# The last key tile of a forgetting head, in four weight units of four row blocks instead of two of eight

## The chip, the cores and the metric

The kernel runs on the 8 cores of one Trainium2 chip, each with its own copy of the program. Each core computes 64 of the 512 tokens' outputs and reads all the weights itself; the cores exchange nothing. The metric is the device time of the slowest core, in microseconds. Three runs of the kernel before gave 508.15, 508.28 and 510.34, so the median is 508.28 us.

## The reference

One layer of a hybrid decoder. A modulated norm of the tokens is projected to a wide set of columns. Those feed three groups: a short gated convolution, a forgetting attention with 6 heads (FoX), and a sparse attention with 6 heads. The three results are concatenated, projected by `w_out`, normalised again and added to the input.

```
h = _rms_norm(x, pre_norm) * (1 + scale) + shift      # scale, shift, gate from c @ w_ada
proj = h @ w_in                                        # all query, key, value, gate columns
cum = cumsum(log_sigmoid(f_logit + b_f))               # forgetting attention
sc = q @ k * HEAD_DIM ** -0.5 + cum_q - cum_k, causal
y_f = softmax(sc) @ v
y = concat(y_conv * silu(z_a), y_f * silu(z_f), y_nsa * silu(z_n)) @ w_out
x = x + gate * _rms_norm(y, post_norm)
```

Every core needs the keys of all 512 tokens for each forgetting head: for head i that is `h @ w_in[:, 128 columns]`, a 128x512 tile of keys, summed over 16 row blocks of 128 rows. It is computed to nearly full 32-bit accuracy from two halves of each operand (`hi`, and `lo`, the rest), with three matmuls for each row block.

## The kernel before

All weights come through one stream in DRAM, cut into units by `load_order` (before the program is built). A unit is one DMA from SyncE's queue into one slot of a ring of 12 buffers, `w_raw` (`NRAW = 12`). A slot holds up to 1024 columns of 128 partitions, 512 KB. Unit u can be requested when unit u - 12 has been used up (`unit_used`, counted by TensorE). The units come in a fixed order, and every engine walks the same list.

The list is written by `weave`, which spreads several lists of units over each other: each gets positions (i + 0.5) / length, times a factor. The factor of the key tile is `KF_OVER`. Numbers below with a w count the weight units in that list, in the order in which TensorE uses them.

The last stretch, from w174 on, is what the change touches. It holds 32 units `out`, each half of one row block of `w_out`, and the units `tile` of the only key tile not computed before, that of head 5 (`kf 5`; the keys of heads 0 to 4 come early in the kernel). An `out` unit is two matmuls of 512 columns with the 64 own tokens as weights (the trace has 4 records for it, since each 32-bit matmul is recorded as two). A `tile` unit of eight row blocks is 24 matmuls (L596 to L598) into bank 4.

Two kinds of units differ in how they are prepared. An `out` unit goes straight from its slot to TensorE. A `tile` unit is split: ScalarE writes the `hi` half (L935, `hi_half`), VectorE subtracts to get `lo` (L1122, `lo_half`), into one of four `hi` buffers (`NSPLIT = 4`). `ISSUE` says behind which weight unit these two steps stand in ScalarE's and VectorE's order: up to 5 units ahead (`LOOK`), and as soon as the `hi` buffer is free.

Between the units stand tasks, by a table (`plan_tasks`) that gives each a weight unit after which it runs, on every engine. In the last stretch these are: the last own panel's copy out of bank 4 (`own_stage`, L1043), its transpose (`own_turn`, L765), the logarithms of the forget gates (`logf`) and their cumulated sums (`cum`, L798, then ScalarE L1074 and VectorE L1406), and three forgetting jobs of two heads each: `score` (L817 to L819), the softmax on VectorE and ScalarE, `turn` (L840), `mix` (L871) and `mix_turn` (L887). The third job needs the key tile of head 5. The first `out` unit over rows of a forgetting pair needs that pair's `mixed`. Bank 4 is used by the own panels too, so the first `tile` unit waits for the last `own_stage`.

Of the kernel before, what the change touches and what calls it, by code (L numbers as in the profile page):

```python
# [31 lines left out]
P = 128  # L32
D = 2048
S = 512
KT = D // P
# [110 lines left out]
OUT_ORDER = [*range(CT), *range(CT + HF, KT), *range(CT, CT + HF)]  # L146

OUT_SPLIT = KT - 4
KF_OVER, GATES_END = 0.4, 0.6


def weave(*lists, last_over=1.0, over=None):

    over = over or [1.0] * (len(lists) - 1) + [last_over]
    spots = [((i + 0.5) / len(l) * over[n], n, item) for n, l in enumerate(lists) for i, item in enumerate(l)]
    return [item for _, _, item in sorted(spots, key=lambda s: s[:2])]


def load_order():

    units = []

    def early(step):
        return [("early", (e,), (k1 - k0) * P) for e, (at, _, k0, k1) in enumerate(EARLY) if at == step]

    def gate(a, b):
        return [("ada", (2 * KT + t // 2, t % 2), HALF) for t in range(a, b)]

    for k in range(KT):
        units += [("ada", (n, half), HALF) for half in range(2) for n in (KT + k, k)]  # L170
        units += [("first", (k,), FIRST_W)] + early(k)
    units += weave(gate(0, GATES_TAIL), early(KT))

    def tile(name, i):
        return [("tile", (name, i, k, 8), 8 * P) for k in (0, 8)]

    def panel(b):
        n, step = sum(w for _, w, _ in PANELS[b]), PANEL_STEP[b]
        return [("panel", (b, k, step, n), step * n) for k in range(0, KT, step)]

    def own(j):
        n = OWN_PANELS[j][1]
        step = 4 if n <= 256 else 2
        return [("own", (j, k, step, n), step * n) for k in range(0, KT, step)]

    units += panel(0)[:1]
    units += weave(panel(0)[1:], [("cmp", (q,), 4 * CMP_HID) for q in range(16)],
                   [u for j in range(QN_LAST + 1) for u in own(j)], gate(GATES_TAIL, GATES_A))
    units += spread_own(weave(panel(1) + panel(2), [u for j in range(QN_LAST + 1, NOP) for u in own(j)],
                              gate(GATES_A, GATES_B), last_over=GATES_OVER))  # L190
    units += weave([("out", (i, half), HALF) for i in range(OUT_SPLIT) for half in range(2)],
                   [u for i in range(KF_EARLY, HF) for u in tile("kf", i)], gate(GATES_B, 2 * KT),
                   over=[1.0, KF_OVER, GATES_END])
    units += [("out", (i, half), HALF) for half in range(2) for i in range(OUT_SPLIT, KT)]
    return units


def spread_own(units):

    units = list(units)  # L200
    for n in range(len(units)):
        if units[n][0] == "own" and units[n][1][1] == 0:
            before = [u for u in range(n) if units[u][0] == "own"]
            between = units[before[-1] + 1:n] if before else units[:n]
            if not any(u[0] == "panel" for u in between):
                later = [u for u in range(n, len(units)) if units[u][0] == "panel"]
                if later:
                    units.insert(n, units.pop(later[0]))
    return units
# [1360 lines left out]
```

## Time and profile before

| | |
|---|---|
| median of three runs | 508.28 us (508.15 to 510.34) |
| the profiled execution | 509.0 us, span of its slowest core (core 3) 506.7 us |
| spans of the 8 cores | 497.2 to 506.7 us; even cores up to 498.9, odd ones from 503.7 |
| TensorE matmul, weight load | 464.4 us (92%), 309.8 us (61%) |
| VectorE, ScalarE, GpSimd | 302.2 us (60%), 163.2 us (32%), 115.1 us (23%) |
| DMA | 151.33 MB, mean 299 GB/s |
| granted TensorE clock, mean over the span | 0.986 on core 3 |

Times in the rows are microseconds from the start of the span of the core named, which is core 3 unless another is. A matmul's row in the timeline gives its start and its duration; since matmuls overlap, what one costs in a run of them is the distance from start to start.

### The profile page before, as it was taken

Reading aid. Unit: us, or ns where it says so; the run is one execution under the profiler, and the core shown is the slowest. Engines: PE = TensorE matmul, PEld = TensorE weight load, DVE = VectorE, ACT = ScalarE, POOL = GpSimd, SP = SyncE. Lnnn points to the kernel's source line nnn. Section 1 sums busy time; section 2 is a strip of 40 time slices with the busy share of each in tenths; the row PEclk is TensorE's granted clock in tenths of the full one; section 3 lists DMA queues with packets and bytes.
Section 4 is the critical chain, followed back from the end, with each engine's and each line's share of the span. In section 5 each row is a group of like instructions: output and inputs, shape, how many; then the busy total and the mean of one; then the engine's idle time right before and its main releaser. Section 6 shows DMA issues by size and latency. Waiting matters only on the chain.

```text
span 506.7 us, 6082 instructions; the slowest of 8 cores (497.2 to 506.7 us)
## 1 busy us (share of the span) xinstructions
PE 464.4 (92%) x2296; PEld 309.8 (61%) x2296; DVE 302.2 (60%) x478; ACT 163.2 (32%) x269; POOL 115.1 (23%) x55
## 2 busy tenths in 40 slices
PE   0866998999998999799999999989999999999995
PEld 0454786877776887466555666666555575765341
DVE  1889999898799847112333378996746644221112
ACT  3661435443433341002111325553122221132112
POOL 0046687764797860000000000000000000000000
PEclk9989899999999999989999999999999999999998
DMA  8999999999999967999999999999999999997893
GB/s 216 323 331 334 302 271 336 284 305 274 305 311 312 310 203 183 292 341 321 314 341 337 302 289 324 333 324 327 312 304 331 339 313 306 342 316 235 238 358 109
DMA packets 47175, 151.33 MB, mean 299 GB/s; under 512 B 5493, under 2 KB 6533, under 8 KB 46636
## 3 DMA queue, kind: packets, MB, share of 16 engines
q1 hardware_dynamic: 46924, 150.68, 93.7%
q8 instruction: 18, 0.29, 0.2%
q10 hardware_dynamic: 192, 0.27, 0.1%
q14 instruction: 9, 0.07, 0.0%
q0 software_dynamic: 32, 0.01, 0.0%
HBM read 150.39 MB, written 0.55 MB: 298 GB/s over the span
## 4 chain that ended last, share of the span: by engine, by line
PE 60%; DMA 14%; DVE 11%; issue 6%; POOL 3%; SPq 3%; ACT 2%; DVEq 0%; ACTq 0%
DMA w_raw<-stream 13%; PE bank L731 11%; PE bank L596 11%; PE bank L597 9%; PE bank L598 9%; DVE w_raw L1176 8%; PE bank L752 6%; PE bank L742 2%; DVE w_lo L1122 2%; POOL w_lo L1442 2%; DMA rel<-rel_bias 2%; PE bank L641 1%; PE bank L607 1%; SPq L571 1%; POOL h_lo L1447 1%
## 5 line engine op out<-in xcount | busy, mean ns | idle before, releaser
L935 ACT ACTIVATE w_hi<-w_raw 128x512 fp32r<-128x512 f32 (+6 forms) x92 | 73.2, 798 | 175.5 <-DMA w_raw<-stream 161.6
L1122 DVE TENSOR_TENSOR w_lo<-w_raw,w_hi 128x512 fp32r<-128x512 f32 (+2 forms) x58 | 49.3, 857 | 80.5 <-ACT w_hi L935 80.1
L1442 POOL TENSOR_TENSOR w_lo<-w_raw,w_hi 128x896 fp32r<-128x896 f32 (+7 forms) x34 | 84.0, 2476 | 37.1 <-ACT w_hi L935 37.1
L596 PE MATMUL bank<-w_hi,h_hi 128*128 128x512 f32 (+1 forms) x192 | 73.0, 380 | 1.9 <-DVE w_lo L1122 1.9
L597 PE MATMUL bank<-w_lo,h_hi 128*128 128x512 f32 (+1 forms) x192 | 68.8, 359 | 0.0
L598 PE MATMUL bank<-w_hi,h_lo 128*128 128x512 f32 (+1 forms) x192 | 68.7, 358 | 0.0
L731 PE MATMUL bank<-w_raw,xo_mix 128*64 128x512 f32 (+2 forms) x288 | 66.2, 561 | 1.1 <-DMA w_raw<-stream 1.1
L596 PEld LDWEIGHTS bank<-w_hi,h_hi 128*128 128x128 f32 x192 | 36.4, 190 | 27.8 <-issue 18.8
L596 PE MATMUL bank<-h_hi,w_hi 128*128 128x512 f32 x112 | 44.6, 398 | 3.8 <-POOL w_lo L1442 2.0
L598 PE MATMUL bank<-h_hi,w_lo 128*128 128x512 f32 x112 | 43.7, 390 | 0.0
L597 PE MATMUL bank<-h_lo,w_hi 128*128 128x512 f32 x112 | 43.7, 390 | 0.0
L641 PE MATMUL bank<-h_hi,w_hi 128*128 128x512 f32 x112 | 30.6, 415 | 11.1 <-ACT h_hi L988 11.1
L598 PEld LDWEIGHTS bank<-w_hi,h_lo 128*128 128x128 f32 x192 | 36.5, 190 | 5.6
L597 PEld LDWEIGHTS bank<-w_lo,h_hi 128*128 128x128 f32 x192 | 36.4, 190 | 4.5 <-issue 0.2
L1447 POOL TENSOR_TENSOR h_lo<-x_mix,h_hi 128x512 fp32r<-128x512 f32 x16 | 30.6, 1912 | 24.2 <-ACT x_mix L992 24.2
L1176 DVE CUSTOM_DVE_ANT_0 w_raw<-w_raw,c_bc,cols 128x1024 f32<-128x1024 f32 x16 | 33.1, 2067 | 4.9 <-DMA w_raw<-stream 4.9
L1176 DVE CUSTOM_DVE_ANT_0 w_raw<-w_raw,c_bc,half_sh 128x1024 f32<-128x1024 f32 x16 | 35.7, 2231 | 0.0
L1176 DVE CUSTOM_DVE_ANT_0 w_raw<-w_raw,c_bc,b 128x1024 f32<-128x1024 f32 x16 | 30.0, 1875 | 6.5 <-DMA w_raw<-stream 6.5
L1176 DVE CUSTOM_DVE_ANT_0 w_raw<-w_raw,c_bc,half_sc 128x1024 f32<-128x1024 f32 x16 | 32.7, 2044 | 0.0
L641 PEld LDWEIGHTS bank<-h_hi,w_hi 128*128 128x128 f32 x112 | 21.5, 196 | 17.4 <-ACT h_hi L988 8.9
L731 PEld LDWEIGHTS bank<-w_raw,xo_mix 128*64 128x64 f32 x288 | 17.0, 136 | 22.8 <-issue 17.0
L752 PE MATMUL bank<-w_raw,zs 128*64 128x512 f32 x128 | 30.8, 602 | 0.0
(203 smaller groups left out, 600.2 us busy)
## 6 DMA issues: line engine op xcount, KB each, us to landing
w_raw<-stream SPq DMA_DIRECT2D x224, 512.0 KB, 9.6
w_raw<-stream SPq DMA_DIRECT2D x34, 256.0 KB, 9.7
w_raw<-stream SPq DMA_DIRECT2D x18, 448.0 KB, 10.1
x_sb<-x SPq DMA_DIRECT2D x4, 1024.0 KB, 12.2
w_raw<-stream SPq DMA_DIRECT2D x7, 384.0 KB, 6.0
w_raw<-stream SPq DMA_DIRECT2D x8, 274.0 KB, 8.3
w_raw<-stream SPq DMA_DIRECT2D x8, 262.0 KB, 8.5
bias_t<-t_rows SPq DMA_DIRECT2D x6, 128.0 KB, 6.5
```

The costliest lines, as they stand in the source:

```text
L596: pe.matmul(dst, a_hi, b_hi, start=first, stop=False)
L597: pe.matmul(dst, a_hi, b_lo, start=False, stop=False)
L598: return pe.matmul(dst, a_lo, b_hi, start=False, stop=last)
L641: pe.matmul(bank[m][:, :], hi[:, cs[m]], h_hi[:, k, :], start=k == 0, stop=False)
L731: mm = pe.matmul(dst[rows, 0:n], xo_mix[:, k, 0:OWN], raw(w)[:, ws], start=k < 2, stop=k >= KT - 2)
L742: mm = pe.matmul(bank[6 - a][rows, w1 * CMP_HID:(w1 + 1) * CMP_HID], tokens, raw(w)[:, cs], start=r < 2, stop=r >= CMP_STRIDE - 2)
L752: mm = pe.matmul(bank[half][n * OWN:(n + 1) * OWN, :], zs[:, m, :], raw(w)[:, n * S:(n + 1) * S], start=i == 0, stop=i == KT - 1)
L935: act.activation(split(w)[0], raw(w), ACT.Copy).then_inc(hi_done, 1)
L1122: dve.tensor_tensor(lo, raw(w), hi.bitcast(F32), ALU.subtract).then_inc(lo_done, 1)
L1176: dve.tensor_tensor_reduce(src, src, c_bc[:, half * HALF:(half + 1) * HALF], scale, mid[:, i:i + 1] if half else bias, ALU.mult, ALU.add, ...
L1442: pool.tensor_tensor(lo, raw(w), hi.bitcast(F32), ALU.subtract).then_inc(pool_lo, 1)
L1447: pool.tensor_tensor(h_lo[:, k, :], x_mix[:, k % 2, :], h_hi[:, k, :].bitcast(F32), ALU.subtract).then_inc(h_ready, 1)
```

## The change

The `tile` units hold four row blocks (12 matmuls, 256 KB) in place of eight (24 matmuls, 512 KB), so the key tile of head 5 has four units in place of two. The factor of its places goes from 0.4 to 0.35.

```diff
 OUT_SPLIT = KT - 4
-KF_OVER, GATES_END = 0.4, 0.6
+KF_OVER, GATES_END = 0.35, 0.6
+
+TILE_STEP = 4
...
     def tile(name, i):
-        return [("tile", (name, i, k, 8), 8 * P) for k in (0, 8)]
+        return [("tile", (name, i, k, TILE_STEP), TILE_STEP * P) for k in range(0, KT, TILE_STEP)]
```

The units come out so. Before: two `out`, tile, five `out` (w177 to w181), tile (w182), then the other 25 `out` without a break by a tile. After: one `out` (w174), tile (w175), two `out`, tile (w178), two `out`, tile (w181), two `out`, tile (w184), then the other 25 `out`. The tasks keep their weight-unit numbers: `own_turn` at w176, `cum` at w179, the first forgetting job's `score` at w180, the second's at w186, the third's at w192. The changed kernel has two weight units more, w209 being the last in place of w207. Everything ahead of w174 is computed in the same order; only the splitting of the tile's units, which is done ahead, stands at other places there. The lines of the changed kernel are numbered two higher.

On TensorE, from the last own panel (L731) to the cumulated sums (L798). L752 is an `out` unit's two matmuls, L596 to L598 the tile's three per row block, L765 the last own panel's transposes. Before:

```order
L731 MATMUL bank<-w_raw,xo_mix 64x256 x4
L752 MATMUL bank<-w_raw,zs 64x512 x4
L596 MATMUL bank<-h_hi,w_hi 128x512
L597 MATMUL bank<-h_lo,w_hi 128x512
L598 MATMUL bank<-h_hi,w_lo 128x512
...
L765 MATMUL bank<-cst,staged 128x128 x2
L752 MATMUL bank<-w_raw,zs 64x512 x6
L798 MATMUL bank<-cst,fl 6x128 x10
```

After (lines two higher):

```order
L733 MATMUL bank<-w_raw,xo_mix 64x256 x4
L754 MATMUL bank<-w_raw,zs 64x512 x2
L598 MATMUL bank<-h_hi,w_hi 128x512
...
L754 MATMUL bank<-w_raw,zs 64x512 x2
L767 MATMUL bank<-cst,staged 128x128 x2
L754 MATMUL bank<-w_raw,zs 64x512 x2
L598 MATMUL bank<-h_hi,w_hi 128x512
...
L754 MATMUL bank<-w_raw,zs 64x512 x2
L800 MATMUL bank<-cst,fl 6x128 x10
```

Where the dots stand, a tile unit goes on: 24 matmuls in all before, 12 after. Before, the sums have five `out` units and one tile unit of 24 ahead of them; after, four `out` units and two tile units of 12.

On ScalarE, from the copy of the second half of the last value panel (L1059) on. L935 writes `hi` of a tile unit, L1043 is `own_stage`, L1069 and L1071 belong to `logf`, L1074 to `cum`. Before:

```order
L935 ACTIVATE w_hi<-w_raw 128x1024
L1059 ACTIVATE vals<-bank 128x262 x2
L1043 ACTIVATE staged<-bank 128x256
L1069 ACTIVATE fe<-fe 128x24
L1071 ACT_TABLE_LOAD
L1071 ACTIVATE fe<-fe,one_c 128x24
L935 ACTIVATE w_hi<-w_raw 128x1024
L1074 ACTIVATE cum_T<-bank 6x512
```

After (lines two higher):

```order
L937 ACTIVATE w_hi<-w_raw 128x512
L1061 ACTIVATE vals<-bank 128x262 x2
L937 ACTIVATE w_hi<-w_raw 128x512
L1045 ACTIVATE staged<-bank 128x256
L1071 ACTIVATE fe<-fe 128x24
L1073 ACT_TABLE_LOAD
L1073 ACTIVATE fe<-fe,one_c 128x24
L937 ACTIVATE w_hi<-w_raw 128x512 x2
L1076 ACTIVATE cum_T<-bank 6x512
```

The `hi` half of the second tile unit now stands ahead of `own_stage` and of the whole `logf` chain, and two more halves stand ahead of the copy of the sums. VectorE's order changes in the same way with the `lo` halves.

## Rows read from the trace of the kernel before

**Rows 1.** Spans and mean granted clock of two cores.

```profile
core 0: 497.2 us, clock 0.988
core 3: 506.7 us, clock 0.986
```

**Rows 2.** Chain that ended last: start, us, what; from the last stretch.

```profile
456.69 2.29 PE bank L798 x20
459.01 0.60 ACT cum_T L1074
...
460.45 1.08 PE bank L817 x4
...
493.75 6.18 PE bank L752 x28
499.95 0.70 ACT y_sq_out L1028 x2
```

**Rows 3.** Windows: from:to, length, busy us (records) by engine, clock, DMA share, GB/s.

```profile
400.00:440.00 40.00, 39.65 (x257) 26.31 (x258) 15.81 (x36) 8.66 (x17) 0.00 (x0) 1.00 0.99 323
446.00:463.00 17.00, 16.53 (x82) 8.64 (x80) 4.32 (x14) 5.03 (x7) 0.00 (x0) 1.00 0.94 320
463.00:469.00 6.00, 6.00 (x28) 4.59 (x28) 0.87 (x5) 0.88 (x3) 0.00 (x0) 1.00 0.47 129
469.00:475.00 6.00, 6.00 (x28) 2.00 (x28) 0.08 (x1) 1.14 (x2) 0.00 (x0) 1.00 0.80 231
475.00:495.00 20.00, 20.00 (x127) 8.25 (x125) 3.61 (x13) 3.43 (x9) 0.00 (x0) 1.00 1.01 327
```

**Rows 4.** Timeline of TensorE: start, duration, what; around both tile units.

```profile
446.12 1.94 PE L752 MATMUL bank<-w_raw,zs 128*64 128x512 f32 x8
447.99 0.50 PE L596 MATMUL bank<-h_hi,w_hi 128*128 128x512 f32 x1
448.33 0.39 PE L597 MATMUL bank<-h_lo,w_hi 128*128 128x512 f32 x1
...
453.58 0.38 PE L765 MATMUL bank<-cst,staged 128*128 128x128 f32 x2
...
461.80 0.39 PE L819 MATMUL bank<-cum_T,head_rows 6*128 6x512 f32 x1
462.12 1.08 PE L752 MATMUL bank<-w_raw,zs 128*64 128x512 f32 x4
463.13 0.50 PE L596 MATMUL bank<-h_hi,w_hi 128*128 128x512 f32 x1
...
468.83 1.08 PE L752 MATMUL bank<-w_raw,zs 128*64 128x512 f32 x4
```

**Rows 5.** Timeline of ScalarE: two splits' spacing, and the last own panel's copy.

```profile
416.28 0.64 ACT L935 ACTIVATE w_hi<-w_raw 128x524 fp32r<-128x524 f32 x1 [3.94 <-DMA w_raw<-stream]
416.82 0.58 ACT L1043 ACTIVATE staged<-bank 128x512 f32<-128x512 f32 x1
...
445.20 0.67 ACT L1059 ACTIVATE vals<-bank 128x262 f32<-128x262 f32 x2 [6.19 <-PE bank L598]
446.23 0.38 ACT L1043 ACTIVATE staged<-bank 128x256 f32<-128x256 f32 x1 [0.35 <-PE bank L731]
```

**Rows 6.** Timeline of VectorE: the last step of the forget gates' logarithms.

```profile
448.93 0.17 DVE L1403 TENSOR_TENSOR fl<-fl,fe 128x24 f32<-128x24 f32 x1
```

**Rows 7.** DMA issues by size, whole span: count, KB each, us to landing.

```profile
w_raw<-stream SPq DMA_DIRECT2D x224, 512.0 KB, 9.6
w_raw<-stream SPq DMA_DIRECT2D x34, 256.0 KB, 9.7
```

**Rows 8.** Stream requests from 440 us on, and the last one's time to landing.

```profile
L555 SPq DMA_DIRECT2D w_raw<-stream x26: 327/328/609, 440.5 to 487.6; - x26
...
w_raw<-stream SPq DMA_DIRECT2D x1, 512.0 KB, 10.5
```

**Rows 9.** Timeline of TensorE, last block: core 3, then core 0.

```profile
493.68 6.23 PE L752 MATMUL bank<-w_raw,zs 128*64 128x512 f32 x28
...
483.66 6.59 PE L752 MATMUL bank<-w_raw,zs 128*64 128x512 f32 x28
```

## The prediction

> **What bounds the kernel now.** I read the spans of the cores first. Core 3 needs 506.7 us and core 0 497.2 [rows 1], so only what happens on the slow cores counts; an effect on core 0 alone has 9.5 us to spare. Then the chain that ended last. From the first `out` units to the end it stays on TensorE, with one detour: the sums (L798) at 456.69, ScalarE and VectorE taking them over from 459.01, and the first score (L817) at 460.45 [rows 2]. The chain's last block is 28 `out` records in 6.18 us, and only then the closing steps from 499.95 [rows 2].
>
> The windows say the same. TensorE is busy 16.53 of 17.00 us between 446 and 463, and all of the 6, 6 and 20 us after that [rows 3]. The missing 0.47 is the wait for the sums. So in the stretch that the change touches the slow core has no waits for weights at all: it is a string of matmuls, and a new order of the same matmuls can only win what TensorE waits for. That is 0.47 us, and the change doesn't touch it: after it the sums still have one `out` unit between them and the score.
>
> The DMA engines tell another story in the same windows. Their share is 0.94, then 0.47 between 463 and 469, then 0.80, then 1.01 up to 495 [rows 3]. The hole lies where the second tile unit runs, 463.13 to 468.83 [rows 4]: it frees no slot for 5.7 us, and the ring of 12 is full. This hole is what a finer cut would fill. Whether that is worth anything depends on who is late at the end. The last stream request goes out at 487.6 and lands 10.5 us later, at 498.1 [rows 8]. The last block starts at 493.68 and its 28 records take 6.16 us with steps of about 0.215 (worked out below), so the last four start near 493.68 + 0.15 + 24 x 0.215 = 499.0 [rows 9]. The weights are 0.9 us early. Core 0's same block took 6.59 against 6.23 [rows 9], so there TensorE did wait 0.36 us for weights, but that core ends 9.5 us before the slowest.
>
> **The change, part by part.** The number of matmuls stays the same, and so do the bytes. What changes on TensorE is how often it goes from one kind of matmul to another.
>
> First the price of a block of `out` units. Eight records take 447.99 - 446.12 = 1.87 us, four take 463.13 - 462.12 = 1.01 [rows 4]. That is (1.87 - 1.01) / 4 = 0.215 for each record and 1.01 - 4 x 0.215 = 0.15 for each block. Before there are 16 blocks of `out` units, after there are 18 (w174, w176, w177, w179, w180, w182 and w183 together, w185, then the same eleven as before): +2 x 0.15 = +0.30.
>
> Second, the way into a tile. Its first matmul takes 448.33 - 447.99 = 0.34 us to the next start. The other 23 take (453.58 - 448.33) / 23 = 0.228 [rows 4]. So entering costs 0.11. From an `out` unit it happens twice before and three times after: +0.11. The fourth entry comes straight from the score's last matmul. That one takes 462.12 - 461.80 = 0.32 until an `out` unit follows [rows 4]; with a tile behind it I take 0.23, as inside the tile: -0.09. I take its entry as free, since score and tile have the same shape; the other end is 0.11 more.
>
> Third, the way out. The first tile, left for a transpose, took 453.58 - 447.99 = 5.59. The second, left for an `out` unit, took 468.83 - 463.13 = 5.70 [rows 4]. Leaving for an `out` unit costs 0.11, once before and four times after: +0.33.
>
> Sum on TensorE: 0.30 + 0.11 - 0.09 + 0.33 = +0.65 us, all of it on the chain, since nothing else is late there. Its bounds: 0.3 if only the blocks count and the tile's edges vanish in overlap, 0.8 if the fourth entry costs as well.
>
> Now the waits that could be new.
> The first tile unit waits for `own_stage`, since it uses the same bank. It comes at about 446.12 + 1.01 = 447.1, where it came at 447.99 [rows 4]. On ScalarE the `hi` half of the second tile unit now stands between the value copies, which end at 445.87, and the stage. The nearest row is a half of 524 columns, after which the next instruction starts 0.54 later (416.28 to 416.82). So the stage starts at 446.4 rather than 446.23 and ends at 446.8, 0.3 us before it is needed [rows 5]. Cost nothing, if that unit has landed; if it were late, the tile would be late with it, and `own_turn` and the gates' logarithms behind it on ScalarE.
> The logarithms end on VectorE at 448.93 + 0.17 = 449.1 [rows 6]; one `hi` and one `lo` half ahead of them push this by some 1.1 us, to 450.2. TensorE comes to the sums after four `out` units and two tile units, at about 456.3 where it was 456.69 [rows 2]. 6 us of cover, nothing.
> The `lo` halves of the third and fourth unit are wanted at 461.5 and 466, and are made from weights requested before 446; nothing.
> ScalarE's copy of the sums has two `hi` halves ahead of it, not one, both of which can be done by 452; nothing.
> The third job needs the finished key tile after w191, the tile ends at w184: nothing.
>
> Then the ring. Every unit behind the last tile unit is a full `out` unit. When the last tile unit is done, 12 units further on can be requested, and 13 are left unrequested in both kernels (u291 to u303 before, u293 to u305 after). By the sum the last tile unit ends at 468.83 before and near 469.3 after. In both cases the DMA queue is nearly empty then: before, by the hole; after, because at 459.7 to 464.4 a shorter hole stays and three requests near 464.4, 465.4 and 466.3 can't fill more than it. So the last landings stay where they were, within 0.5 us, while their use moves 0.65 us later. Ahead of that point the smaller units leave 1 MB less in the ring, two `out` units more to be fetched after 447, at 512 KB and 320 GB/s [rows 3] 1.6 us each or 3.3 in all. The idle time of the DMA engines from 446 to 475 is 17 x 0.06 + 6 x 0.53 + 6 x 0.20 = 5.4 us [rows 3], which covers it.
>
> The trace says that smaller requests are no worse for the slot's user: 34 of 256 KB landed after 9.7 us, 224 of 512 KB after 9.6 [rows 7], and the stretch from 400 to 440, with units of 262 KB among full ones, ran at 323 GB/s [rows 3]. The queue is deep, so the fixed part of one request lies under the others.
> The Trainium skill speaks against smaller transfers (DMA: Bandwidth & Descriptors, sections "Anatomy of one DMA" and "Bandwidth"): about 2.0 us of each DMA is fixed, and DMAs should be batched to 1 MiB or more. Taken one after the other, two DMAs more would be an estimated 4 us of queue time by that page. The two medians in the trace don't agree with it for a queue that is always full, since half the bytes did not land sooner and cost no rate.
>
> Sum: the profiled execution took 509.0 us, 506.7 of span and 2.3 around it. The change makes it 509.65. That execution was 0.7 above the median of the runs, 508.28, so the forecast is 508.28 + 0.65 = 508.9 us.
>
> **The rivals.**
> A, the hole in the DMA is worth something. If in the timed runs the slow cores end on weights, as core 0 does with its 0.36 us [rows 9], filling the hole of 6 x 0.53 = 3.2 us brings up to 3.2 - 0.65 = 2.5 us: 505.7. For it: DMA share 1.01 from 475 to 495 and a margin of only 0.9 us. Against it: TensorE's busy time is full in every window behind 463, so the profiled core had nothing to give, and the count of 13 unrequested units says that the hole's end doesn't move the last landings.
> B, the ring holds fewer bytes, and the end becomes late (the slower side). The 3.3 us of fetching moved behind 447 don't fit into the idle time, because it lies in pieces ahead of releases, and the last unit lands up to 3.3 us later. It decides from the point where the last landing comes after its use, 0.9 + 0.65 = 1.55 us: up to +1.75, together 508.9 + 1.75 = 510.7. With a fixed cost for two requests as large as one unit's 1.6 us each it is 3.2 more, 513.9. For it: the small margin. Against it: 5.4 us idle, and the equal count of units left.
> C, the `hi` half in front of `own_stage` is late. It pushes the first tile by up to that half's 0.64 us [rows 5], less the 0.3 of cover: 508.9 + 0.35 = 509.2. For it: its unit is requested only a few units ahead. Against it: in the row ScalarE starts each such half as the weights land and had been idle 3.94 us before, so the weights are what sets it, and here it stands later than these.
>
> **How the numbers follow.** The forecast gets 0.74, A 0.08, B 0.12, C 0.06. A change of less than 0.5% (2.5 us) can't be told from none by a measurement of this kernel. The forecast and C lie inside, and so does most of A's reach and half of B's. That gives faster 0.07, same 0.82, slower 0.11. The range of the forecast alone is 508.28 + 0.3 to 508.28 + 0.8 with the spread of the runs (508.15 to 510.34) about it. To hold 8 in 10 I let it reach half of A's gain down, to 507.3, and B's first value up, to 510.8.
>
> **What would show it.** In the changed trace: 18 blocks of `out` records, the same 128 records in all; 12-matmul tile units of 2.8 to 2.9 us; the stretch from the first `out` record to the last block's end at 54.4 us instead of 499.93 - 446.12 = 53.8; TensorE's only wait there again near 0.47 for the sums; the DMA share between 463 and 469 well above 0.47 and the time unchanged all the same. A wait of TensorE on weights in the last block of a slow core would show B, a first tile more than 0.1 us after the `out` unit ahead of it C. The prediction is wrong if the slow cores' time in that stretch shrinks by more than 0.5 us or grows by more than 1.5, or if the stretch ahead of w174, which the change leaves alone, comes out different by more than the spread of the runs.

## The result and the profile after

The changed kernel ran 22 times beside 22 runs of the kernel before. Its median was 510.48 us against 508.29. These medians contain runs in which the cores of one die had a lower clock; the comparison leaves those out and gives a ratio of 1.003, with a 95% interval of 1.0018 to 1.0043. That is +1.5 us, between +0.9 and +2.2. Forecast were +0.65 us (508.9, range 507.3 to 510.8), and that a change of this size could not be told from none. The sign and the place were right. The size was too small, since the interval begins above 0.65, and it is clear of 1, so a change of 0.3% could be told after all.

The profiled execution of the changed kernel took 508.54 us, half a microsecond less than the one of the kernel before, and its slowest core is another one:

```profile
core 0: 505.2 us, clock 0.988
core 5: 506.1 us, clock 0.988
```

So the spans alone, beside [rows 1], say nothing about a change of one or two microseconds. Which cores are late differs from execution to execution, and it is decided before w174. What can be compared is the length of a stretch on a core that waits for nothing. I take the stretch from the start of the first `out` record to the start of the first closing matmul (L924, in the changed kernel L926). Before, it ends on core 3 with this row:

```profile
499.84 0.38 PE L924 MATMUL bank<-y_sq,cst 128*128 128x1 f32 x2
```

That makes 499.84 - 446.12 = 53.7 us, and it is 53.7 on five of the other cores as well. After, on core 5, TensorE's timeline has these rows (start, duration, what):

```profile
444.27 1.08 PE L754 MATMUL bank<-w_raw,zs 128*64 128x512 f32 x4
445.27 0.50 PE L598 MATMUL bank<-h_hi,w_hi 128*128 128x512 f32 x1
448.26 1.08 PE L754 MATMUL bank<-w_raw,zs 128*64 128x512 f32 x4
...
450.65 0.50 PE L598 MATMUL bank<-h_hi,w_hi 128*128 128x512 f32 x1
453.61 1.08 PE L754 MATMUL bank<-w_raw,zs 128*64 128x512 f32 x4
...
459.79 0.39 PE L821 MATMUL bank<-cum_T,head_rows 6*128 6x512 f32 x1
460.11 0.50 PE L598 MATMUL bank<-h_hi,w_hi 128*128 128x512 f32 x1
460.91 0.39 PE L598 MATMUL bank<-h_hi,w_hi 128*128 128x512 f32 x1
461.59 0.39 PE L598 MATMUL bank<-h_hi,w_hi 128*128 128x512 f32 x1
463.04 1.94 PE L754 MATMUL bank<-w_raw,zs 128*64 128x512 f32 x8
464.91 0.50 PE L598 MATMUL bank<-h_hi,w_hi 128*128 128x512 f32 x1
467.89 1.08 PE L754 MATMUL bank<-w_raw,zs 128*64 128x512 f32 x4
...
491.02 7.95 PE L754 MATMUL bank<-w_raw,zs 128*64 128x512 f32 x36
498.90 0.38 PE L926 MATMUL bank<-y_sq,cst 128*128 128x1 f32 x2
```

The stretch is 498.90 - 444.27 = 54.6 us, +0.9. The four tile units take 2.99, 2.96, 2.93 and 2.98 us from their first matmul to the next `out` record, 11.86 in all. The two of before took 5.59 + 5.70 = 11.29 [rows 4]: +0.57. The last block holds 36 records in 498.90 - 491.02 = 7.88 us, which is 0.15 + 36 x 0.215, so it doesn't wait for weights. On five cores of this execution the stretch is 54.6 to 54.7, on the others 54.8 to 55.1; core 2, with 55.1, has a wait for weights of 0.2.

The windows of the same core lie 1.9 us earlier than [rows 3], since its first `out` record does (the columns are the same):

```profile
444.00:461.00 17.00, 16.52 (x80) 8.52 (x77) 5.21 (x17) 5.48 (x9) 0.00 (x0) 1.00 0.89 293
461.00:467.00 6.00, 6.00 (x27) 3.62 (x26) 0.86 (x5) 0.82 (x2) 0.00 (x0) 1.00 0.34 100
467.00:473.00 6.00, 6.00 (x29) 2.26 (x29) 0.70 (x3) 1.20 (x2) 0.00 (x0) 1.00 0.88 283
473.00:493.00 20.00, 20.00 (x129) 8.29 (x127) 2.99 (x11) 3.44 (x9) 0.00 (x0) 1.00 1.04 334
```

TensorE is full as before. But the hole in the DMA's work didn't go away: a share of 0.34, where it was 0.47, and 0.89 in the 17 us ahead of it, where it was 0.94. SyncE's requests show why. These are the two that enclose the hole, on core 3 before and on core 5 after (start, time for issuing, what):

```profile
463.24 0.33 SPq L555 DMA_DIRECT2D w_raw<-stream  x1
468.94 0.33 SPq L555 DMA_DIRECT2D w_raw<-stream  x1
...
458.01 0.33 SPq L557 DMA_DIRECT2D w_raw<-stream  x1
463.14 0.33 SPq L557 DMA_DIRECT2D w_raw<-stream  x1
```

Before, no slot came free for 5.7 us, while the second tile unit ran. After, it is 5.1 us: the third tile unit is only half as long, but it stands directly behind the wait for the sums and the first score, with no `out` unit between. Cutting the tile moved the gap instead of closing it.

A second difference stands behind the stretch. From the first closing matmul to the end the odd cores need 7.1 to 7.2 us where they needed 6.8 to 6.9; the even ones stay within 6.8 to 7.0. It is in SyncE's last two stores. Its timeline row (start, time for issuing both, what) and its wait for their landing, first for core 5 of the kernel before:

```profile
500.70 1.16 SPq L590 DMA_DIRECT2D out<-fin  x2
SPq L364 <- DMA out<-fin: 2.4, 1, 2.4
```

and for core 5 of the changed kernel:

```profile
501.45 1.40 SPq L592 DMA_DIRECT2D out<-fin  x2
SPq L366 <- DMA out<-fin: 2.8, 1, 2.8
```

The closing is thus some 0.3 us longer on half of the cores, though nothing in its code changed.

### The profile page after: what moved, and what is told of

It reads as the page before. It is cut to its first block, busy times and chain, and to the rows that moved or that the text cites. A ratio compares the mean times of both kernels' runs of the same rounds, so it can differ in the third digit from the quotient of the medians.

```text
span 506.1 us, 6090 instructions; the slowest of 8 cores (498.1 to 506.1 us)
## 1 busy us (share of the span) xinstructions
PE 464.3 (92%) x2296; PEld 309.2 (61%) x2296; DVE 301.1 (60%) x480; ACT 163.5 (32%) x271; POOL 114.4 (23%) x55
## 4 chain that ended last, share of the span: by engine, by line
PE 57%; DMA 15%; DVE 15%; issue 5%; POOL 4%; ACT 3%; SPq 1%; DVEq 0%; ACTq 0%
DMA w_raw<-stream 13%; PE bank L598 10%; DVE w_raw L1178 10%; PE bank L733 10%; PE bank L599 9%; PE bank L600 9%; PE bank L754 6%; DMA x_sb<-x 3%; DVE w_lo L1124 3%; POOL w_lo L1444 2%; PE bank L744 2%; PE bank L643 1%; POOL h_lo L1449 1%; PE bank L649 1%; PE bank L646 1%
## 5 line engine op out<-in xcount | busy, mean ns | idle before, releaser
L1444 POOL TENSOR_TENSOR w_lo<-w_raw,w_hi 128x896 fp32r<-128x896 f32 (+7 forms) x34 | 80.3, 2367 | 42.8 <-ACT w_hi L937 42.8
L598 PE MATMUL bank<-w_hi,h_hi 128*128 128x512 f32 (+1 forms) x192 | 72.5, 377 | 2.2 <-DVE w_lo L1124 2.2
L598 PEld LDWEIGHTS bank<-w_hi,h_hi 128*128 128x128 f32 x192 | 36.0, 188 | 28.2 <-issue 15.2
L598 PE MATMUL bank<-h_hi,w_hi 128*128 128x512 f32 x112 | 45.4, 405 | 6.4 <-POOL w_lo L1444 3.9
L1449 POOL TENSOR_TENSOR h_lo<-x_mix,h_hi 128x512 fp32r<-128x512 f32 x16 | 33.5, 2092 | 20.3 <-ACT x_mix L994 20.3
L1178 DVE CUSTOM_DVE_ANT_0 w_raw<-w_raw,c_bc,half_sh 128x1024 f32<-128x1024 f32 x16 | 37.1, 2320 | 0.0
L1178 DVE CUSTOM_DVE_ANT_0 w_raw<-w_raw,c_bc,cols 128x1024 f32<-128x1024 f32 x16 | 31.0, 1940 | 1.5 <-DMA w_raw<-stream 1.5
L598 PEld LDWEIGHTS bank<-h_hi,w_hi 128*128 128x128 f32 x112 | 21.4, 191 | 16.6 <-issue 8.2
```

The source lines that it names most:

```text
L598: pe.matmul(dst, a_hi, b_hi, start=first, stop=False)
L1178: dve.tensor_tensor_reduce(src, src, c_bc[:, half * HALF:(half + 1) * HALF], scale, mid[:, i:i + 1] if half else bias, ALU.mult, ALU.add, ...
L1444: pool.tensor_tensor(lo, raw(w), hi.bitcast(F32), ALU.subtract).then_inc(pool_lo, 1)
L1449: pool.tensor_tensor(h_lo[:, k, :], x_mix[:, k % 2, :], h_hi[:, k, :].bitcast(F32), ALU.subtract).then_inc(h_ready, 1)
```

## The experiments

Three theories went into them. T: the cost is the turns between tile and `out` units on TensorE, +0.9. S: besides, some 0.6 us are lost outside that stretch. R, from the prediction's rival B: with fewer bytes in the ring the weights come late at the end.

**The kernel before, once more.** No edit.

> The kernel before, unchanged, against itself: ratio 1.000 with an interval that shows what five rounds can tell. The stretch from the first out record to the closing matmul should be 53.7 us on every core that doesn't wait for weights. If that stretch differs by more than 0.1 us between executions, the trace can't carry the argument on tenths of a microsecond.

The ratio was 0.9989 (0.9975 to 1.0004): this many runs tell about 0.15%, 0.7 us. The stretch was 53.6 to 53.8 us on six cores. The other two, at 55.0 and 54.6, waited 0.7 and 0.4 us for weights. So the ruler holds on cores without such waits, and before too a core now and then ends on its weights.

**The changed kernel, twice more.** No edit.

> The changed kernel once more beside the others. Theory T (the cost is the turns between tile and out units on TensorE): the last stretch 54.6 us, +0.9, and the time +0.9, ratio 1.002. Theory S (besides the turns, the smaller transfers or the changed order on ScalarE and VectorE cost some 0.6 us more, outside that stretch): ratio 1.003, with slow cores whose first out record comes 0.6 us later than in the kernel before.

> The changed kernel a third time, beside the kernel with fewer turns. Theory T: stretch 54.6 us, ratio 1.002. Theory S (0.6 us more outside the stretch): ratio 1.003 or more again and slow cores whose first out record comes later than before's by as much.

The ratios were 1.0016 (0.9998 to 1.0033) and 1.0030 (1.0014 to 1.0047). The stretch is 54.6 or 54.7 on five cores of the first execution and six of the second, 54.8 to 55.3 on the others. T is confirmed for the stretch. On S the times are not sharp enough: one ratio speaks for T alone, the other for more. Nor do the traces show the later first `out` record that S asked for: on the slowest core it came at 446.1 and 442.4 us in the two of the kernel before, and at 444.3, 442.3 and 443.9 in the three of the changed one. Their scatter would hide 0.6.

**Small units, but TensorE's order as before.**

```diff
+    cut = []
+    for kind, where, n in units:
+        if kind == "tile":
+            name, i, k, step = where
+            cut += [("tile", (name, i, k + d, step // 2), n // 2) for d in (0, step // 2)]
...
-        tasks[w].append((name, i))
+        tasks[as_now(w)].append((name, i))
```

`as_now` moves each task by the units added ahead of it, so that it stands where it did.

> Four tile units of four row blocks, but in two adjacent pairs, so that TensorE's instructions stand exactly as in the kernel before and only the transfers (256 KB), the splits on ScalarE and VectorE and the ring's contents differ. Theory T: last stretch 53.7 us as before, time within 0.2 us of before. Theory S: stretch 53.7 but the time +0.6 us. If the hole in the DMA's work at the second tile is worth something, nothing shows here, since it stays.

The ratio was 0.9985 (0.9971 to 1.0000), and the stretch 53.7 on six cores; core 3, at 54.6, waited 0.2 for weights, and core 7 had 54.0. Seen from core 5, this is the `out` units' row (minimum, median and maximum in ns, first and last start):

```profile
L775 PE MATMUL bank<-w_raw,zs x128: 590/592/644, 442.8 to 495.9; 128*64 128x512 f32 x128
```

53.1 us from first to last start; in the changed kernel it is 54.1:

```profile
L754 PE MATMUL bank<-w_raw,zs x128: 590/592/643, 444.3 to 498.4; 128*64 128x512 f32 x128
```

With the turns taken away and the transfers of 256 KB kept, the +0.9 is gone. On these six cores the small transfers, the moved splits on ScalarE and VectorE and the ring's contents cost nothing on this stretch. S, with its 0.6 us for the small transfers and the moved splits, would make a ratio of 1.0012, outside the interval. The closing kept its 7.1 to 7.2 us on the odd cores, so that part goes with the four units and not with their places.

**Eight units of two row blocks.**

```diff
-TILE_STEP = 4
+TILE_STEP = 2
```

> Eight tile units of two row blocks (128 KB), one after each of the first out units. Theory T by the terms measured in the changed kernel: 16 blocks of out units as before, 8 entries into a tile at 0.11 instead of 2 and 5 to 8 exits at 0.11 instead of 1, so a last stretch of 53.7 + 0.7 + 0.4 to 0.8 = 54.8 to 55.2 us and the time +1.1 to +1.5. Theory S: the number of transfers grows by 6, not 2, so 0.6 us x 3 = 1.8 more, +2.9 to +3.3.

The ratio was 1.0066 (1.0042 to 1.0091), +3.3 us, above T's +1.1 to +1.5. The best core (core 4) had a stretch of 55.8 with 0.2 us of waits, the slowest one 59.0 with these:

```profile
PE bank L754 <- DMA w_raw<-stream: 2.6, 7, 0.8
```

All eight cores waited for weights. S, which gave nearly the right total, has it in the wrong place: the first `out` record comes no later than in other kernels, and it is the stretch that grew. Here the price is two things, the turns and the late weights. Each of the seven waits also costs more than its own length. Two of them, from core 3 (the wait before a row stands in brackets):

```profile
489.86 1.08 PE L754 MATMUL bank<-w_raw,zs 128*64 128x512 f32 x4 [0.53 <-DMA w_raw<-stream]
491.12 1.08 PE L754 MATMUL bank<-w_raw,zs 128*64 128x512 f32 x4 [0.18 <-DMA w_raw<-stream]
```

From start to start it is 1.26 us, where four records in a run take 4 x 0.215 = 0.86: 0.18 of wait and 0.22 besides. Taking 2.6 and 7 x 0.22 off the 59.0 leaves 54.9, which is what T said for the turns alone.

**Eight units, but TensorE's order as before.** The edit of the second experiment with `step // 4`, run twice.

> TensorE's instructions word for word as in the kernel before, but the key tile comes in eight units of 128 KB, four in each of its two runs. Theory T (turns on TensorE only): stretch 53.7 us and no wait for weights. Theory R (smaller units leave fewer bytes in the ring of 12, so the weights come late at the end; that is what added up to 4 us to the 54.8 to 55.2 forecast for eight interleaved units): waits for weights in the out units and a stretch of 54.5 to 57 us although no turn was added.

> Eight units of 128 KB with TensorE's order as in the kernel before, again, since the first time its chip ran at a lower clock. Theory R: cores without waits for weights at 53.7 us, but several cores with waits in the out units and 54.5 to 57 us; ratio 1.001 to 1.005. Rival: no waits, all cores 53.7.

The first time the mean granted clock was 0.92 to 0.94, and the kernel before took 524.7 us beside it, so only the stretch is compared; in it the clock was 1.00 on all cores. Five cores waited for weights, with stretches up to 56.7, that one on the slowest core, and three did not wait. The second time the ratio was 1.001 (0.9998 to 1.0022). Seven cores had 53.7 to 54.0 without such a wait and one had 56.4:

```profile
PE bank L776 <- DMA w_raw<-stream: 1.2, 5, 0.5
```

That core was not a slow one. So eight small units bring late weights without a single turn more, but not always and not on every core. R is right in kind. The expectation of waits on several cores came true on one chip and not on the other. What R alone doesn't explain is why all eight cores waited when the same eight units were spread between the `out` units: there the places of the small units must matter too, and no run separates that.

**A smaller ring, with no small unit.** The kernel before, run twice with this:

```diff
+                if u >= 282:
+                    sp.wait_ge(unit_used, W_OF[u - 9] + 1)
+                elif u >= NRAW:
```

> The kernel before with all its 512 KB units, but from unit 282 on a request waits for the unit 9 places back in place of 12, so the ring holds at most 9 in the last stretch. Theory R: it is the bytes in the ring that count, so this shows waits for weights in the last stretch as the eight small units did, the stretch 55 to 59 us. Rival M (it is the small transfers themselves that are slow): no unit is small here, so the stretch stays near 53.7, at most 54.5.

> The kernel before with at most 9 units in the ring from unit 282 on, again. Theory R: waits for weights of 1.5 to 3 us on all cores, stretch 56.5 to 59 us and a ratio of 1.006 to 1.010, with no small transfer. Rival M: stretch near 53.7.

The first time, again at a lower mean clock, all cores waited 1.8 to 3.2 us for weights. The stretches were 56.8 to 58.7 on the six cores that had a clock of 1.00 in them, and 59.1 and 60.0 on the two that had 0.97. The second time the ratio was 1.0072 (1.0059 to 1.0086), the stretches 55.9 to 58.9. From the slowest core, core 4:

```profile
PE bank L754 <- DMA w_raw<-stream: 2.3, 6, 1.1
```

Three slots of 512 KB fewer cost 3.6 us, although each transfer is as large as before. So fewer bytes asked for ahead are enough to make weights late; small transfers aren't needed for it. Whether 128 KB transfers cost something besides wasn't isolated.

**Fewer turns than before.** Both tile units in one run behind the third `out` unit, and the second and third score one unit earlier:

```diff
+    tiles = [u for u in range(len(units)) if units[u][0] == "tile"]
+    units[tiles[0]:tiles[0] + 2] = [units[tiles[0] + 1], units[tiles[0]]]
+    units.insert(tiles[0] + 2, units.pop(tiles[1]))
...
-        at(w, "score", j)
+        at(w - (j > NJ - PAIRS), "score", j)
```

> The other way: both tile units of eight row blocks in one run, behind the third out unit, and the second and third forgetting job's scores right behind the transposes of the job before instead of one out unit later. Theory T: 3 blocks of out units and one entry into a tile fewer, 3 x 0.15 + 0.11 = 0.56 us, a stretch of 53.1 to 53.2 us, ratio 0.999. If the one long run of 11 us without a freed slot starves the end, there are waits for weights and the stretch is above 53.7.

> The kernel with fewer turns again, since the first time its chip ran at a lower clock. Theory T: a stretch of 53.2 to 53.3 us on cores that don't wait for weights, 0.45 less than before and 1.35 less than the changed kernel; ratio to before 0.999. If the long run of 11 us starves the end: waits for weights on some cores and a ratio over 1.000.

The first time, at the lower mean clock, six cores had 53.2 to 53.3 with a clock of 1.00 in the stretch, and two had 54.4 with 0.97. The second time the stretch was 53.3 on all eight cores and no core waited for weights, in spite of a run of 11 us that frees a slot only once. From its core 7:

```profile
445.07 0.44 PE L768 MATMUL bank<-cst,staged 128*128 128x128 f32 x2
456.33 1.08 PE L755 MATMUL bank<-w_raw,zs 128*64 128x512 f32 x4
...
462.90 4.51 PE L755 MATMUL bank<-w_raw,zs 128*64 128x512 f32 x20
467.35 0.66 PE L843 MATMUL bank<-cst,prob 128*128 128x128 f32 x4
467.93 1.08 PE L820 MATMUL bank<-kf_early,qf 128*64 128x512 f32 x4
```

The 48 tile matmuls stand between the transposes at 445.07 and the record at 456.33, 20 `out` records come without a break, and the score follows the transposes directly. The expectation of e6_fewer_turns was 53.1 to 53.2, with 0.15 for each of three blocks saved. The saving came out smaller, in part because a block in front of a score is cheaper. In the kernel before, core 3:

```profile
472.15 1.08 PE L752 MATMUL bank<-w_raw,zs 128*64 128x512 f32 x4
473.06 1.03 PE L817 MATMUL bank<-kf_early,qf 128*64 128x512 f32 x4
```

These four records take 0.91 us and not 1.01, so merging such a block saves 0.05; two of the three were of this kind. The wait for the sums also grew from 0.47 to 0.54. The rest of the difference wasn't taken apart. The gain of 0.4 us against before is visible on every core of the trace and not in the time: ratio 0.9998 (0.9985 to 1.0012). This kernel is faster than the changed one, measured beside it in e8_after_b, by the ratios' difference, 0.3%; the stretches differ by 54.6 - 53.3 = 1.3 us. It is the same as the kernel before.

**Two requests more on SyncE's queue.** The kernel before, with the causal mask in three loads in place of one (VectorE waits for all three):

```diff
-                    sp.dma_start(causal[:, :], causal_in).then_inc(causal_loaded, 16)
+                    for c0, c1 in ((0, 256), (256, 384), (384, S)):
+                        sp.dma_start(causal[:, c0:c1], causal_in[:, c0:c1]).then_inc(causal_loaded, 16)
```

> The kernel before with the causal mask loaded in three requests in place of one, so SyncE's queue carries two requests more, as in the changed kernel, and no unit or instruction of the weights changes. Theory Q (the longer closing comes with the number of requests ahead on that queue): the last wait for the stores 2.8 us in place of 2.4, the closing on odd cores 7.1 to 7.2 us in place of 6.8, stretch 53.7, ratio 1.0005 at most. Rival (the tile's smaller units or their place do it): last wait 2.4 us and closing as before.

The ratio was 0.9993 (0.9975 to 1.0011), the stretch 53.6 to 53.7 everywhere. Core 5's rows:

```profile
493.37 1.39 SPq L591 DMA_DIRECT2D out<-fin  x2
SPq L364 <- DMA out<-fin: 2.8, 1, 2.8
```

These are the changed kernel's 1.40 and 2.8, all but 0.01, with the key tile cut as before. The closing took 7.1 to 7.2 us on the odd cores and on one even one. So the number of requests ahead on that queue does it, and not the tile. With six more (eight small units) the wait is 3.0 to 3.3 us, on even cores too, and the issue back at 1.16 to 1.18. Why, no run tells.

## Why the prediction was right or wrong

**What bounds the stretch.** Right. TensorE's string of matmuls set the end before and after. The equal stretch of 53.7 with small units in pairs, and 53.3 with an even longer run of tile matmuls, show it.

**The blocks of `out` units, +0.30.** Right, for the two blocks that were added: there are 18, and the x4 and x8 that stand in front of a tile, `own_turn`, `turn` or the sums still follow 0.15 + 0.215 for each record. The 0.15 isn't the price of every block, though. In front of a score or of `mix` it is 0.05 in both traces, as the 0.91 us above shows.

**The ways into a tile and out of it, +0.11, -0.09 and +0.33.** Mis-sized, and this is the step that failed. The fourth entry, from the score, was taken as free because the shapes are the same. Its first row block took 460.91 - 460.11 = 0.80 us and the next one 0.68, as behind an `out` unit. And the score's last matmul took 460.11 - 459.79 = 0.32, no less than with an `out` unit behind it [rows 4]. So both exceptions fall: 4 entries and 4 exits at 0.11 against 2 and 1, +0.55, with the blocks +0.85. Measured was +0.9 instead of the 0.65, and above the 0.8 that was given as its upper bound, which allowed for only one of the two exceptions.

**How small a change can be told.** Wrong. Under 0.5% was said to be no different from none; with 22 executions of each kernel the interval of 1.0018 to 1.0043 lies above 1.

**The new waits, priced at nothing.** Right, with the cover about as worked out. ScalarE's rows in the changed kernel:

```profile
443.84 0.63 ACT L937 ACTIVATE w_hi<-w_raw 128x512 fp32r<-128x512 f32 x1
444.36 0.39 ACT L1045 ACTIVATE staged<-bank 128x256 f32<-128x256 f32 x1
```

The stage ended at 444.75, 0.5 us before the tile's first matmul at 445.27. The gates' logarithms ended 3.9 us behind the first `out` record (forecast 4.1), and the sums came only at 10.3. The wait before the first score stayed at 0.47. Rival C didn't occur.

**The ring.** The conclusion was right, that the last landings don't become late on the slowest core. The picture behind it was half wrong: a DMA share well above 0.47 in the hole was named as a sign, and it was 0.34, because the gap without a release only shrank from 5.7 to 5.1 us and moved forward. Rival B's mechanism exists, and a ring of 9 shows it (1.0072), as do some cores with eight small units; two units of 512 KB less in the ring show at most single waits of 0.2 us on cores that aren't the slowest. Rival A wasn't put to the test, since the hole stayed. Against it speaks only that a run of 11 us without a release cost nothing.

The fixed 2.0 us that the prediction names from the Trainium skill (DMA: Bandwidth & Descriptors, section "Anatomy of one DMA") is measured there on DMAs issued by GpSimd. The stream here goes through SyncE's queue, and in it two transfers more, with TensorE's order kept, left the stretch at 53.7 us.

**What wasn't priced at all.** The two requests more on SyncE's queue, which lengthen the closing by some 0.3 us on the odd cores. The prediction counted each queue's bytes and slots but took the end for fixed. Stretch and closing together make +1.2 us, ratio 1.0024, inside the intervals of all three comparisons. The remaining 0.3 to the first one's centre is within its uncertainty, and nothing here says that it is real. The 0.3 us of the closing are seen in the traces only, and in no measured time. The kernel with two requests more has them and came out at 0.9993 (up to 1.0011). The kernel with pairs has them too and came out at 0.9985, with 1.0000 as the upper end of its interval, which doesn't fit well. The kernel before against itself gave 0.9989 beside it, so that centre may be low by as much.

## What to carry to other kernels

Where an engine is full, a finer interleaving costs each turn between kinds of work, and wins only what that engine had been waiting for: first look whether it waits. Count the turns from the written order and take their price from start-to-start distances in the trace, in front of the same neighbour. Don't exempt a turn because the neighbours look alike. A ring with a fixed number of slots holds fewer bytes when its units shrink, so cutting units finer and smoothing the transfers work against each other; and effects under 0.2% are read from a stretch that repeats on many cores, not from the time.

## What the runs showed of the hardware

TensorE pays for each change between these kinds of matmul. A block of 512-column `out` matmuls of 64 weight columns costs 0.15 us besides its 0.215 for each record when a tile, `own_turn`, `turn` or the sums follow (1.01 for four), but 0.05 when a score or `mix` follows (0.91). Entering the three-matmul product of the tile costs 0.11 (0.34 to the second start, 0.228 after), and leaving it for an `out` unit 0.11 (5.70 against 5.59 for 24 matmuls). It pays too where score and tile, alike in shape, meet (0.80 against 0.68 us for a row block). A wait for weights inside a block of `out` matmuls costs some 0.22 us besides its own length (1.26 us for four records with 0.18 of wait).

The time that SyncE's final stores take depends on how many requests went ahead on its queue: 2.3 to 2.4 us of waiting on odd cores with the kernel before, 2.8 with two requests more, 3.0 to 3.3 with six. On even cores two more left it at 2.5 to 2.6, but for one core with 2.8, and six made it 3.0 to 3.1 or, once, 3.2. The cause stays open.
